# Hybrid trunk step in split fp32: one weight-block sum on GpSimd moved behind the next split

## The edit

In GpSimd's list for a fast group, the sum (1, 6) is issued after the split of product 8 instead of after that of product 7. The order was split 7, sum (1, 6), split 8, split 9; it becomes split 7, split 8, sum (1, 6), split 9. The line is executed once in each of the four stages; no other engine's instructions change.

```diff
                     if FAST[g]:
                         for m in range(5, MS):
                             block_lo(layer, g, m)
-                            if m == AT[0, 6]:
+                            if m == AT[0, 7]:
                                 block_sum(layer, g, 1, 6)
                         for q in range(3):
                             split_n(ud + MS + q)
```

## The program it belongs to

```python
def trunk(x, start_pos, pool_bufs, conv_bufs, ffn_bufs, p):
    for layer in range(DEPTH):                       # 2 layers
        h = rmsnorm(x, p["mix_norm"][layer])
        ...                                          # a token mixer, added to x
        h = rmsnorm(x, p["ffn_norm"][layer])
        up = h @ p["w_up"][layer]                    # 1024 -> 2 * 2816
        c, fb = causal_dwconv(up, ffn_bufs[layer], p["ffn_conv_w"][layer], p["ffn_conv_b"][layer])
        x = x + (jax.nn.silu(c[..., :D_FF]) * c[..., D_FF:]) @ p["w_down"][layer]
    return rmsnorm(x, p["final_norm"])
```

## Baseline

| | before |
|---|---|
| median of 3 runs | 1210.4 us (1210.16 to 1212.29) |
| the profiled execution: time, span | 1212.29 us, 1210.6 us |
| TensorE busy | 1188.2 us (98%) |
| VectorE busy | 733.0 us (61%) |
| GpSimd busy | 614.4 us (51%) |
| ScalarE busy | 515.0 us (43%) |
| chain that ended last | PE 89%, DVE 4%, ACT 3%, DMA 1%, POOL 1% |
| granted TensorE clock, mean | 0.995 |

### Its profile

The page is one execution under the profiler, slowest core; times in us unless marked ns, Lnnn a source line. Parts: engine busy times, 40 slices in busy tenths (PEclk is TensorE's granted clock), DMA queues, the critical chain, the costliest instruction groups (busy, mean ns, idle before and its releaser), DMA issues.

```text
span 1210.6 us, 21634 instructions
## 1 busy us (share of the span) xinstructions
PE 1188.2 (98%) x8636; PEld 1157.9 (96%) x8636; DVE 733.0 (61%) x1468; ACT 515.0 (43%) x881; POOL 614.4 (51%) x628
## 2 busy tenths in 40 slices
PE   7999999999999999999999999999999999999996
PEld 7887799999999999999999999999999999999996
DVE  5999555557945688455512754355786557855542
ACT  6333455444434454343512533344443444433354
POOL 4643435437954469542454323434588355874330
PEclk9999999999999999999999999999999999999998
DMA  6310124321342203422322222322223221242212
GB/s 240 112 36 27 45 74 132 103 70 35 106 140 70 77 28 106 140 74 68 124 84 87 66 84 66 116 81 70 69 70 140 70 81 59 71 140 83 66 40 79
DMA packets 33652, 103.74 MB, mean 86 GB/s; under 512 B 4880, under 2 KB 6928, under 8 KB 33552
## 3 DMA queue, kind: packets, MB, share of 16 engines
q1 hardware_dynamic: 29344, 98.40, 24.7%
q10 hardware_dynamic: 4224, 4.22, 1.1%
HBM read 98.29 MB, written 4.79 MB: 85 GB/s over the span
## 4 chain that ended last, share of the span: by engine, by line
PE 89%; DVE 4%; ACT 3%; DMA 1%; POOL 1%; issue 1%; ACTq 0%; SPq 0%; DVEq 0%
PE psum L399 70%; PE psum L597 13%; PE psum L495 3%; DVE psum L1750 1%; DVE psum L1638 1%; POOL w_lo L1260 1%; DVE squares_sum L1849 1%; PE psum L439 1%; DMA w_raw<-in_w_down 1%; PE psum L677 1%; DVE block_lo L1638 1%; PE psum L447 0%; ACT psum L1024 0%; DMA w_raw<-in_w_in_ab 0%; DVE arena L1818 0%
## 5 line engine op out<-in xcount | busy, mean ns | idle before, releaser
L399 PE MATMUL psum<-x_hi,w_hi 128*128 128x288 f32 x1856 | 402.1, 298 | 6.7 <-ACT w_hi L745 6.7
L399 PE MATMUL psum<-x_hi,w_lo 128*128 128x288 f32 x1856 | 398.5, 296 | 1.1 <-POOL w_lo L1180 1.1
L399 PE MATMUL psum<-x_lo,w_hi 128*128 128x288 f32 x1856 | 398.2, 296 | 0.0
L1180 POOL TENSOR_TENSOR w_lo<-w_raw,w_hi 128x1024 fp32r<-128x1024 f32 (+2 forms) x104 | 230.7, 2223 | 277.8 <-ACT w_hi L745 277.5
L399 PEld LDWEIGHTS psum<-x_hi,w_hi 128*128 128x128 f32 x1856 | 300.0, 189 | 8.9 <-ACT w_hi L745 6.7
L399 PEld LDWEIGHTS psum<-x_hi,w_lo 128*128 128x128 f32 x1856 | 299.8, 189 | 1.5 <-POOL w_lo L1180 1.5
L399 PEld LDWEIGHTS psum<-x_lo,w_hi 128*128 128x128 f32 x1856 | 300.0, 189 | 0.0
L1750 DVE SCALAR_TENSOR_TENSOR psum<-arena,params,psum 128x608 f32<-128x608 f32 x176 | 150.6, 855 | 88.6 <-ACT psum L1024 84.2
L1180 POOL TENSOR_TENSOR w_lo<-arena,w_hi 128x1024 fp32r<-128x1024 f32 (+1 forms) x52 | 120.1, 2310 | 131.5 <-ACT w_hi L745 131.5
L745 ACT ACTIVATE w_hi<-w_raw 128x1024 fp32r<-128x1024 f32 (+2 forms) x104 | 100.3, 968 | 88.7 <-PE psum L399 79.4
L597 PE MATMUL psum<-block_hi,w_hi 128*128 128x288 f32 x448 | 133.5, 298 | 0.1
(11 more groups left out here) (184 smaller groups left out, 1501.4 us busy)
## 6 DMA issues: line engine op xcount, KB each, us to landing
w_raw<-in_w_up SPq DMA_DIRECT2D x44, 512.0 KB, 3.3
arena<-in_w_up SPq DMA_DIRECT2D x44, 512.0 KB, 3.3
w_raw<-in_w_down SPq DMA_DIRECT2D x16, 512.0 KB, 3.7
arena<-in_w_down SPq DMA_DIRECT2D x16, 512.0 KB, 3.6
w_raw<-in_w_in_c SPq DMA_DIRECT2D x16, 512.0 KB, 3.2
w_raw<-in_w_in_ab SPq DMA_DIRECT2D x12, 512.0 KB, 3.8
w_raw<-in_w_out_ab SPq DMA_DIRECT2D x16, 256.0 KB, 2.6
w_raw<-in_w_out_c SPq DMA_DIRECT2D x8, 512.0 KB, 3.2
```

What stands on the lines that cost most here:

```text
L399: last = nc.tensor.matmul(PS[:, 2 * (q % 2 if slot is None else slot) + half, 0:HALF], w[q][:, k * P:(k + 1) * P], r[:, r_at, half * HALF: ...
L1180: nc.gpsimd.tensor_tensor(w_lo[slot][:, 0:nk * P], raws[RAW_SLOT[RAW[u]]][:, 0:nk * P], w_hi[slot][:, 0:nk * P].bitcast(F32), ALU.subtract ...
```

## Timing with the edit

The kernel now needs 0.58% more time.

| | before | after |
|---|---|---|
| median of 4 runs | 1210.45 us (1210.16 to 1212.29) | 1217.89 us (1217.64 to 1218.13) |
| ratio, 95% interval | | 1.0058 [1.0041, 1.0076] |
| the profiled execution: time, span | 1212.29 us, 1210.6 us | 1216.72 us, 1215.0 us |
| TensorE busy | 1188.2 us | 1187.4 us |
| idle in front of the block products' first matmuls (L597) | 0.1 us | 5.5 us |

The account below looks back on a forecast made before the run. TensorE was taken to set the pace, with GpSimd just ahead of it. Stage losses of 1.1, 1.1, 0.9 and 0.9 us, 4.0 us in all, gave 1214.4 us, range 1212.4 to 1216.2.

Parts of the forecast that it names:

- no gain from an earlier split 8: GpSimd, before product 9: split 8 waits 0.46 us for ScalarE's high part after the sum, so it can't start earlier.
- the slack of product 9: Splits 8 and 9 end 0.16 us before product 9 is due; after the change product 9 waits 0.7 to 1.1 us.
- the term for product 10: Split 10 ends between 310.7 and 311.3 against 310.0 due: 0.7 to 1.3 us in all, including product 9's wait.
- the length of VectorE's sum (1, 3): VectorE's sum before split 10: start moves from 306.31 to about 307.9; split 10 ends between 310.7 and 311.3.
- the smaller loss of the third stage: Split 9 had about 0.3 us of slack in the third stage, so the loss there is a little smaller: 0.9 us.
- The strongest way to the other side: GpSimd and VectorE hinder each other less, each stage loses only 0.5 us: 1212.4 us, within 0.2%; chance of same 0.13.

## Afterwards

### Why the prediction had the direction right and the size too small

The prediction was 1214.4 us, at most 1216.2; measured were 1217.89 us, 7.4 us over the kernel before.

**The main cause.** GpSimd makes one sum of weight blocks for a later product, (1, 6); its split of product 8 is called split 8 here, and so on. The sum used to fill a gap in which GpSimd waited for ScalarE's high part of product 8. Moved behind split 8 it no longer does: GpSimd idles 1.92 us before split 8 where it idled 0.46 us with the sum already done, and the sum's 1.25 us come after it. From there to the moment when product 10 is due there are 4.78 us (303.80 to 308.58). They must hold four GpSimd operations of 1.25 us each, 5.0 us, and beside them VectorE's weight sums (1, 3), which product 10 needs, and (1, 7), each of which delays GpSimd or is delayed by it. Up to product 9 no operation was slowed, and product 9 was 0.67 us late by the moved sum alone; the rest of the 1.70 us by which product 10 was late came through VectorE's sum (1, 3), behind which ScalarE's high part and GpSimd's split of product 10 stand: GpSimd waits 1.29 us for them there. TensorE, which before waited 0.1 us in all four stages together, waits 0.62 us for split 9 and 0.79 us for split 10 in the first stage, and 5.5 us over the four stages; from the beginning of the first stage to the end of the last the kernel takes 5.7 us longer in one pair of traces and 6.2 us in the other.

**Right: no gain from an earlier split 8.** The prediction said that split 8 waits for ScalarE and not for the sum, so nothing starts sooner. After the change it starts, counted from the stage's first product, at 11.39 us; before it was 11.40 us.

**Right: the slack of product 9.** A slack of 0.16 us was read, and a wait of 0.7 to 1.1 us forecast; product 9 started 0.67 us late in the first stage, just under that, since split 9 itself wasn't slowed.

**Wrong: the term for product 10.** It was put at 0.7 to 1.3 us in all, and the four stages at 1.1, 1.1, 0.9 and 0.9 us. Product 10 started 1.68 to 1.71 us late in each of the four. The stages lost 5.7 to 6.2 us together, about 1.5 us each, since the products behind it made up a little. The step that failed is the length of VectorE's sum (1, 3). The prediction moved its start, rightly, and left it little more than its 0.78 us, and charged the hindrance between the two engines to GpSimd's split 9. But before, that sum had begun 0.2 us ahead of split 9, and the split was the one that became longer; after the change the split began 0.07 us ahead of the sum, and the sum took 1.75 us: it ended 0.55 us after split 9 did. With split 9 held back until the sum was done, the sum took 0.69 us. The high part and split 10 stand behind the sum, so nearly all of that added second went to product 10.

The Trainium skill, page "SBUF — State Buffer", section "SBUF: two separate sides", says that a VectorE operation with two SBUF inputs and a GpSimd operation that reads SBUF share one pair of ports as an exclusive lock, and that whichever starts first has it for its whole instruction. The traces agree: 1.75 us for the sum when it came second, 0.69 us alone, and 1.75 us for GpSimd's sum, in place of 1.3, when VectorE's had begun first.

**Also wrong: the smaller loss of the third stage.** It rested on a slack of about 0.3 us there, counted from the start of a stretch in the chain of waits (883.87). The first product starts 0.16 us before that, as in the first stage, so the slack was 0.16 us in both (the splits end at 895.10 + 3.00 = 898.10, and product 9 was due at 883.71 + 14.55 = 898.26). The third stage before, then its first product and product 10 after:

```profile
883.71 0.29 PE L597 MATMUL psum<-block_hi,w_hi 128*128 128x288 f32 x1
```
```profile
885.02 0.29 PE L597 MATMUL psum<-block_hi,w_hi 128*128 128x288 f32 x1
...
902.90 0.41 PE L597 MATMUL psum<-block_hi,w_hi 128*128 128x288 f32 x1 [0.79 <-POOL w_lo L1260]
```

Product 10 was due at 885.02 + 16.17 = 901.19 and starts 1.71 us late, as in the first stage. From there the stage takes 29.07 us; before it took 29.27 us from the due time on (899.88 to 929.15).

**What the failed step is not.** The stretching of VectorE's sum isn't by itself the cause of the loss; without it the loss shows at another place. With split 9 held back so that VectorE's sum ran alone, the kernel took 1217.0 us, with all of the wait at product 9, and the four stages lost 5.6 us. With VectorE's sum freed from the moved one (it then reads an earlier sum of the same size) it took 1217.2 us, again with all of the wait at product 9, and the stages lost 5.7 us. With the moved sum one place later still, behind split 9, it took 1219.7 us, with all of the wait at product 10. With the sum behind split 9 and VectorE's sum freed it took 1215.6 us, and the stages lost 3.6 us. All of these lie 5 to 9 us over the kernel before, in which alone the sum stands in front of split 8. So the lack of time on GpSimd and VectorE makes the larger part of the loss, and the order of the operations behind the gap about a third. How much of it VectorE's sums make was not measured by a run without them.

**The strongest way to the other side,** by which the two engines hinder each other less and a stage loses only 0.5 us, did not come about: even with neither split 9 nor VectorE's sum behind the moved sum, product 10 was 1.18 us late in the first stage.

**The rest.** The medians lie 6.7 and 7.4 us apart in two measurements, the stages explain 5.7 to 6.2; the rest is within the intervals, and no stretch was found that carries it. The stages' loss alone would put the time at 1216.1 to 1216.6 us, about the upper end of the range; that the measured time lies further out is in part this rest, which stays open.

### What to carry to other kernels

An operation that stands in the gap of a waiting engine can be free there and cost more than its own length one place later: here a sum of 1.25 us cost 1.4 to 1.6 us a stage. Add up what the engine has to do between the end of its wait and the next due time of its consumer. Where a VectorE and a GpSimd operation slow each other as these sums and splits did (1.75 us in place of 0.69 or 1.25 for the one that started second), count the two as one queue; a shift of a fraction of a microsecond can turn round which of them waits. Cutting VectorE's sum loose from the moved one left the stages' loss at 5.7 us; only when split 9 no longer stood behind the moved sum either did it fall, to 3.6. A cut that leaves the time unchanged is a sign, as here, that there isn't room enough for the work, but one such cut doesn't show that order costs nothing.

### What the hardware showed beyond that

After TensorE had been idle for 1.77 us in the fourth stage, in one execution of the kernel with the sum behind split 9, its matmuls first ran on at the old pace and from 1054.0 to 1057.3 followed one another at 0.24 us in place of 0.134 us, a granted clock of 0.63 over 1053.0 to 1057.3: that is the lower level of 1.2 GHz for most of the stretch. The stage from there took 30.57 us where the same 216 matmuls took 29.06 us in the first stage, so this wait cost 1.5 us more than its own length. The waits of the other three stages, 1.74 to 1.84 us, had no such consequence, and neither had any wait of the changed kernel, none of which was longer than 0.8 us: the same 216 matmuls took 29.06 to 29.30 us there. Why one wait of four of the same length had it isn't known.
